# A transformer layer with routed experts: identity products taken out between attention and the experts

**Trace summary.** The page is one execution under the profiler, slowest core; times in us unless marked ns, Lnnn a source line. Parts: engine busy times, 40 slices in busy tenths (PEclk is TensorE's granted clock), DMA queues, the critical chain, the costliest instruction groups (busy, mean ns, idle before and its releaser), DMA issues.

```text
span 929.3 us, 15306 instructions
## 1 busy us (share of the span) xinstructions
PE 905.0 (97%) x6005; PEld 466.6 (50%) x6005; DVE 357.8 (39%) x964; ACT 305.4 (33%) x875; POOL 86.6 (9%) x72
## 2 busy tenths in 40 slices
PE   9999999999999899999999999999999999999996
PEld 5545545554447556566666655575333333333333
DVE  0126333234455554656556445774111111111130
ACT  2112221221516665756656556311111111111110
POOL 1000000000020000000000000002222222222111
PEclk9999999999999999999999999999999999999998
DMA  9313110110138201201101041797999999999942
GB/s 357 153 45 120 46 45 0 45 45 4 43 113 324 71 23 46 69 24 47 53 17 69 24 182 68 285 417 286 389 385 388 390 388 391 388 390 381 385 148 42
DMA packets 35156, 164.62 MB, mean 177 GB/s; under 512 B 7888, under 2 KB 9968, under 8 KB 22288
## 3 DMA queue, kind: packets, MB, share of 16 engines
q1 hardware_dynamic: 25632, 143.31, 38.7%
q0 software_dynamic: 6912, 17.32, 7.5%
q10 hardware_dynamic: 2544, 3.05, 1.0%
HBM read 147.10 MB, written 24.41 MB: 185 GB/s over the span
## 4 chain that ended last, share of the span: by engine, by line
PE 93%; DVE 3%; issue 1%; ACT 1%; DMA 1%; DVEq 0%; ACTq 0%
PE ps L1468 20%; PE ps L1843 18%; PE ps L1677 10%; PE ps L1861 9%; PE ps L1486 7%; PE ps L1613 6%; PE ps L1579 5%; PE ps L1593 5%; PE ps L1826 3%; PE ps L1775 2%; PE ps L1527 1%; PE ps L1642 1%; PE ps L1502 1%; PE ps L1695 1%; DVE arena L1201 1%
## 5 line engine op out<-in xcount | busy, mean ns | idle before, releaser
L1468 PE MATMUL ps<-arena 128*128 128x512 f32 (+1 forms) x480 | 186.9, 549 | 0.0
L1843 PE MATMUL ps<-arena 128*32 128x512 f32 x1536 | 170.3, 593 | 0.8 <-ACT arena L992 0.8
L1468 PEld LDWEIGHTS ps<-arena 128*128 128x128 f32 x480 | 90.3, 189 | 92.3 <-issue 89.6
L1677 PE MATMUL ps<-arena 128*128 128x512 f32 x224 | 114.1, 594 | 0.2 <-DVE arena L1155 0.2
L1843 PEld LDWEIGHTS ps<-arena 128*32 128x32 f32 x1536 | 47.3, 109 | 105.4 <-issue 104.3
L876 ACT ACTIVATE arena<-arena 128x256 f32<-128x256 f32 (+6 forms) x144 | 83.0, 577 | 17.5 <-DVE arena L1201 16.6
L1861 PE MATMUL ps<-arena 128*32 128x512 f32 x768 | 87.0, 592 | 0.6 <-ACT arena L1015 0.6
L1120 DVE COPY arena<-ps 128x256 f32<-128x256 f32 (+2 forms) x108 | 46.7, 433 | 97.5 <-PE ps L1593 96.8
L1201 DVE CUSTOM_DVE_ANT_0 arena<-ps,arena 128x256 f32<-128x256 f32 (+6 forms) x144 | 75.0, 540 | 1.4 <-PE ps L1579 1.1
L1416 DVE SCALAR_TENSOR_TENSOR arena<-ps,arena 128x256 f32<-128x256 f32 x24 | 11.6, 485 | 160.2 <-ACT arena L1009 160.2
L1593 PEld LDWEIGHTS ps<-arena 128*128 128x128 f32 (+1 forms) x400 | 44.3, 138 | 48.7 <-issue 35.4
(11 more groups left out here) (175 smaller groups left out, 929.9 us busy)
## 6 DMA issues: line engine op xcount, KB each, us to landing
arena<-in_wexp SPq DMA_DIRECT2D x92, 1024.0 KB, 22.3
arena<-in_x SPq DMA_DIRECT2D x18, 512.0 KB, 4.4
arena<-in_w_in SPq DMA_DIRECT2D x3, 2048.0 KB, 24.0
arena<-in_xT SPq DMA_DIRECT2D x9, 512.0 KB, 3.6
arena<-in_w_out SPq DMA_DIRECT2D x1, 4096.0 KB, 14.5
out_y<-arena SPq DMA_DIRECT2D x8, 512.0 KB, 2.6
h_rows<-arena SPq DMA_DIRECT2D x8, 512.0 KB, 3.0
arena<-in_wexp SPq DMA_DIRECT2D x8, 512.0 KB, 20.6
```

The source lines that it names most:

```text
L1468: ins = mm(bank(Z_BANK[c], 0, CHUNK[c]), xt[:, j, k, :], w_in[:, a:a + CHUNK[c]], start=(k == 0), stop=(k == KD - 1))
L1677: ins = mm(bank(6), turned[t % 2][:, c], w_out[:, c, 512 * n:512 * n + 512], start=(c == 0), stop=(c == KD - 1))
L1843: ins = mm(bank(s % 2)[u:u + UNIT], xgt[:, s % 2, k, u:u + UNIT], stored(expert_of(s, q), k * 512), start=(k == 0), stop=(k == KD - 1), ti ...
```

**Timings so far.**

| what | value |
|---|---|
| time, median of 3 | 930.73 us (930.66 to 931.0) |
| the profiled execution: its own time, its span | 931.08 us, 929.3 us |
| TensorE busy, share of the span | 905.0 us, 97% |
| VectorE, ScalarE, GpSimd busy | 357.8, 305.4, 86.6 us |
| mean granted TensorE clock | 0.996 |
| share of the chain of waits: TensorE, VectorE | 93%, 3% |
| TensorE busy from 600 to 640 us, and from 640 to 680 us | 36.81 us, 40.00 us |
| first expert step's products begin | 635.72 us |

**Task.**

```python
qa, ka, va, qb, kb, vb = _project(x, pos, ...)          # norm, x @ w_in, head norms, rope
oa = _chunk_band_attention(qa, ka, va, A_PREV_CHUNKS, sinks, None)
ob = _chunk_band_attention(qb, kb, vb, B_PREV_CHUNKS, None, rel_bias)
x = x + einsum('nle,ed->nld', concat([_rmsnorm(oa), _rmsnorm(ob)]), w_out)
t = _rmsnorm(x, norm2)
g_logits = t @ w_rg + b_rg                              # 4 groups: softmax, take 1
e_logits = t @ w_re + b_re                              # 8 experts in the group: take 2
for each expert:                                        # out is summed over the experts
    hdn = silu(t @ w_gate) * (t @ w_up) * gate
    out = out + hdn @ w_down
return x + out
```

**Modification.** Every `keep_busy` call between the last attention piece and the first expert step is taken out: 4, 3, 17, 3, 2, 9, 10 and 20 products, 68 in all. The function stays, and so do its calls before and during attention. Nothing else differs.

```diff
@@ -1758,7 +1758,6 @@
             turn_h2(SAMPLE, 0, 0)
             turn_h2(SAMPLE, 1, 3)
             turn_logits(SAMPLE - 1)
-            keep_busy(4)
             pe.wait_ge(s_x2, 2 * LAST)
...
-            keep_busy(3)
             router(SAMPLE)
             pe.wait_ge(s_ota, 2 * LAST + 1)
 
@@ -1790,31 +1788,25 @@
             pe.wait_ge(s_mb, 1)
             positions(0, EARLY).then_inc(s_cum, 1)
             last_out(1, 4, KD).then_inc(s_op, 1)
-            keep_busy(17)
             pe.wait_ge(s_h2, NT)
             for half in range(2):
                 turn_h2(LAST, half, 6 + half)
-            keep_busy(3)
             router(LAST)
-            keep_busy(2)
             turn_logits(LAST)
             pe.wait_ge(s_in, 1)
             for n in range(2 * EARLY):
                 mm(bank(1, 0, 2 * NSTEP), in_row[:, n], in_block[:, n].rearrange("p a c -> p (a c)"), start=(n == 0), stop=False)
-            keep_busy(9)
             pe.wait_ge(s_mb, 2)
             pe.wait_ge(s_rv, NT)
             positions(EARLY, NT)
...
             ins.then_inc(s_cum, 1)
-            keep_busy(10)
             pe.wait_ge(s_in, 2)
...
             ins.then_inc(s_tab, 1)
-            keep_busy(20)
             pe.wait_ge(s_slot, 2)
```

**Predicted.** TensorE waits on small VectorE steps, and any shift of the first expert step reaches the kernel's end. Loss of 4 to 9 us, likeliest 7, less 1.6 us gain: plus 5.3 us, 936.0 us, range 931.5 to 940.0.

**After the run.** The edit cost 0.65% of the run time.

The changed kernel takes 937.14 us (936.33 to 937.82), the kernel before 930.71 us in the same comparison: a ratio of 1.0065, 95% interval 1.0049 to 1.0081, which is 4.6 to 7.5 us slower. The prediction was 936.0 us, 931.5 to 940.0.

A forecast was written before the change was run, and what follows sets the result against it.

The forecast's parts named there:

- three places: Products on the chain between 613 and 635, table products, first expert step: about 5, about 1, 2 to 3 us lost.
- The fall of the clock, read off the kernel's end: After the last products at 921.2 the clock falls within 0.8 us; the same expected in the gaps, to half (1.2 GHz).
- Products between the norm and the first step: Chain products between 613 and 635 take about 5 us at full clock and would take about 5 us more.
- Table products: The routing-table products, 3.30 us, would outlast the VectorE chain beside them by about 1 us.
- First expert step: The first expert step, 3.65 us, would run partly at half clock, 2 to 3 us more.
- The gather: Fetch of the first rows; the burst at 628.30 ends while it is under way, so removing that burst gains nothing.
- The gain of up to 1.6 us from two bursts on the chain: Without the bursts of 0.97 and 0.67 us the output projection could start up to 1.6 us earlier.

**Why the prediction was right.**

**The main cause.** Without the identity products TensorE was idle for 3.98 us while VectorE made the norm of the last tile; the granted clock fell from 1.00 to 0.50 (2.4 to 1.2 GHz) at 613.5 us and stayed there until 644.1 us, and the products on the chain of waits took nearly twice as long: the pieces of the chain that hold them grew by 6.2 us, while the VectorE pieces between them kept their length within 0.15 us. The kernel became slower by 0.65% (0.49 to 0.81%), 6.4 us by the medians. With the six bursts behind the output projection put back alone, the trace shows 1.00 throughout and the time is that of before (ratio 1.0001, 0.9990 to 1.0013). With all eight put back as products that stream 16 columns instead of 128, TensorE had an instruction under way in every microsecond from 609 to 629 us, the clock fell to 0.50 at 614.0 us all the same, and the kernel took 947.9 us: filling the queue was worth nothing without the clock.

The Trainium skill, "TensorE: Matmul & The Clock Gate", Part 1, says that the activity gate of this clock has two states, 1.2 GHz by default and 2.4 GHz released by activity. The trace agrees: half-microsecond stretches show 0.50 or 1.00, but for those in which it changes. The Trainium skill, "Perfetto Trace Analysis", Matmul Optimizations, says that the engine scales its power with utilization and asks for products back to back in batches; the run with thin products differs from it if power is read as the clock and utilization as the profile's busy share, 4.00 of 4 us at 0.50, and the measurement decides.

**Term by term.** The prediction put the loss at three places (about 5 us, about 1 us, 2 to 3 us), took 4 to 9 us for them, likeliest 7, and set 1.6 us of gain against it; its sum was 5.3 us and the result 6.4. Between the same events of the two profiled executions the growth was 6.66 us: 6.20 us at the three places, 0.51 us less for the gather and the VectorE steps, 0.67 us of gain (as measured with the six later bursts put back), and 1.64 us from a short stretch at half clock near 595 us that the prediction didn't have and that comes in some executions only. The mechanism was right. That the sum came so near is in part luck: the loss at these places and the gain were both taken 0.8 to 0.9 us too large, and the short stretch, less the 0.51 us, added 1.1 us that nobody had reckoned with.

- The fall of the clock, read off the kernel's end, where it came 0.4 to 0.5 us after the last products: right, but not as soon. Here it came 3.2 us after the last product, with the three bursts around the norm put back 1.4 us after one, and with the thin products without any gap; the length of the gap by itself didn't tell in these runs when the clock falls.
- Products between the norm and the first step, said to cost about 5 us more: 3.4 us measured (transposes 0.78, router 0.86, late table products 0.85, rows' transposes 0.87). The small position products did not take longer on the chain (0.70 instead of 0.83 us).
- Table products, said to outlast the VectorE steps beside them by about 1 us: right. They took 6.19 instead of 3.30 us, and that piece of the chain, which also holds the logits products ahead of them, grew by 0.95.
- First expert step, said to lose 2 to 3 us: 1.89 measured; the clock came back 3.7 us after it began. In the run with the three bursts around the norm put back it lost 2.57 us, with the clock back 5.2 us after it began, so this term moves with the moment at which the clock returns.
- The gather was left out of the sum. It took 0.36 us less, issued at 633.2 us, when the stream of expert weights had paused (DMA share 0.00 from 633 to 635 us; 0.99 in the microsecond after its issue in the kernel before).
- The gain of up to 1.6 us from two bursts on the chain is the step that failed. Measured with both bursts out and the other six in, it was 0.67 us. The chain names TensorE's last instruction before a step, though the step may wait for something else that ends nearly as late. The first burst (0.97 us) stood almost wholly in the shadow of a VectorE step: in that run the transposes behind it began 0.13 us earlier against the product before them, and then waited 0.66 us for VectorE. The second burst gave the rest of the 0.67 us by which the last tile's norm began earlier, 0.54 us. There nothing of this reached the first expert step, as the gather behind took 5.41 instead of 4.70 us. In the changed kernel's trace it is hidden by the short stretch at half clock: the norm began 20.60 us after the last prompt tile's logits product, where the run with the six later bursts has 18.96 and the kernel before 19.63.

That the gather with the six later bursts back lost this time to the weight loads on the same DMA engines is argued and not shown: counted from the logits product it was issued 0.67 us earlier (37.83 us, before 38.50) and landed no earlier (43.24 us, before 43.20), with a mean DMA share of 0.98 in the 3 us behind its issue, but no run tried it by itself.

**What stays open.** The changed kernel's trace has a short first stretch at half clock as well, 593.0 to 596.5 us. It cost about 1.6 us there: the router products took 1.64 instead of 1.07 us and the first products of the output projection 8.21 instead of 7.13. Three traces of kernels without the same two bursts (with the six later ones, the last one or the three around the norm put back) don't have it, so it isn't what the change always does. Of the four executions of the changed kernel the fastest, 936.33 us, has a mean granted clock of 0.979, the others, 937.09 to 937.82 us, one of 0.977. That fits a first stretch that is missing in the fastest, but of these four only the slowest has a trace. Why the clock falls there in one execution and not in another is open.

**What to carry to other kernels.**

Before taking filler off TensorE, look at what stands behind each gap: the price is not in the filler but in how much TensorE work on the chain runs until the clock is back, here four groups of small products, a set of table products and the first big step, 6.2 us for some 16 us of filler. In the kernel before, six of the eight bursts had ended before the wait behind them did, and taking out the other two alone changed nothing measurable (ratio 1.0001, 0.9990 to 1.0013). Look, too, at when filler starts: the last burst alone, started at half clock, took 6.93 us instead of 4.70 and held up the work that it was to speed up. And a burst that the chain of waits names is no gain until the wait behind it has been looked at.

**What was not expected of the hardware.**

A TensorE that the profile calls busy for every microsecond can run at 1.2 GHz: with identity products of 16 columns in place of 128, 4.00 of 4 us busy at 0.50 granted in each stretch from 617 to 629 us, after a fall at 614.0 us with no gap ahead of it. The time of such bursts is then a cost of its own: the 20 thin products ahead of the gather took 8.68 us, the 20 full ones at full clock 4.70.

Weight loads slow down with the clock too: those of the table products took 333 ns each at 0.50 and 192 ns at 1.00.
